# Output LayerNorm of a hybrid decoder layer: statistics moved from ScalarE sums to VectorE batch statistics, last block stored in four parts

**Profiler page.** One profiled execution on the slowest core, in us unless ns is written; L12 is line 12 of the kernel. 1 busy time (PEld: TensorE's weight loads), 2 busy tenths in 40 slices (PEclk: granted clock), 3 DMA queues, 4 the chain that ended last, 5 costly groups with the idle time before them and its releaser, 6 DMA issues.

```text
span 2578.8 us, 33027 instructions; the slowest of 8 cores (2568.4 to 2578.8 us)
## 1 busy us (share of the span) xinstructions
PE 2360.1 (92%) x11560; PEld 1073.1 (42%) x11560; DVE 1294.3 (50%) x1686; ACT 899.9 (35%) x1517; POOL 170.6 (7%) x314
## 2 busy tenths in 40 slices
PE   1789998799989999999998999989999999999996
PEld 1533333344544444444444433333444444444442
DVE  5745555587764446311454545556777542111145
ACT  0215556555661013210330554556555210010033
POOL 0000000001000000011000000000000000100100
PEclk9889999899999999999998999989999999999998
DMA  8243432244438998766954433323443796654563
GB/s 217 53 83 53 75 61 48 41 71 69 69 53 193 224 205 169 130 108 95 243 183 107 81 59 63 65 45 54 74 71 67 174 230 142 118 95 74 87 207 115
DMA packets 93249, 281.77 MB, mean 109 GB/s; under 512 B 29312, under 2 KB 40192, under 8 KB 80272
## 3 DMA queue, kind: packets, MB, share of 16 engines
q0 software_dynamic: 44640, 159.40, 38.6%
q1 hardware_dynamic: 48448, 120.26, 14.2%
HBM read 390.74 MB, written 37.75 MB: 166 GB/s over the span
## 4 chain that ended last, share of the span: by engine, by line
PE 61%; DVE 16%; ACT 9%; issue 6%; DMA 5%; SPq 2%; DVEq 0%; ACTq 0%; POOL 0%; POOLq 0%
PE ps L424 61%; ACT s_all L398 8%; DVE s_all L412 8%; DMA s_all<-w_o 3%; DVE s_all L888 3%; DVE s_all L408 2%; SPq L533 2%; DVE s_all L401 2%; DMA s_all<-be_bc 1%; DVE s_all L415 1%; DVE s_all L475 1%; DMA s_all<-s_all 1%; ACT L381 1%; DMA s_all<-sink_rows 0%; PE ps L489 0%
## 5 line engine op out<-in xcount | busy, mean ns | idle before, releaser
L424 PE MATMUL ps<-s_all 128*128 128x512 bf16 (+6 forms) x11288 | 2343.1, 377 | 134.9 <-ACT s_all L398 55.4
L424 PEld LDWEIGHTS ps<-s_all 128*128 128x128 bf16 (+3 forms) x11288 | 1055.6, 100 | 1416.9 <-issue 343.3
L398 ACT ACTIVATE s_all<-ps,s_all 128x512 f32<-128x512 f32 (+2 forms) x432 | 255.3, 643 | 924.0 <-PE ps L424 778.1
L412 DVE SCALAR_TENSOR_TENSOR s_all<-s_all 128x1040 f32<-128x1040 f32 (+5 forms) x324 | 481.1, 1485 | 149.3 <-ACT s_all L398 111.7
L398 ACT ACTIVATE s_all<-s_all 128x512 f32<-128x512 f32 (+7 forms) x501 | 369.9, 739 | 439.8 <-DVE s_all L412 155.1
L412 DVE SCALAR_TENSOR_TENSOR s_all<-s_all,ps 128x512 f32<-128x512 f32 x128 | 87.5, 686 | 539.4 <-PE ps L424 538.7
L398 ACT ACTIVATE s_all<-ps 128x512 bf16<-128x512 f32 (+4 forms) x409 | 226.5, 622 | 296.0 <-PE ps L424 255.2
L401 DVE TENSOR_TENSOR s_all<-s_all 128x512 bf16<-128x512 f32 (+5 forms) x330 | 189.6, 584 | 229.1 <-ACT s_all L398 200.0
L412 DVE SCALAR_TENSOR_TENSOR s_all<-ps,s_all 128x512 f32<-128x512 f32 (+3 forms) x276 | 187.9, 723 | 86.2 <-DMA s_all<-r_s 45.9
L433 POOL DMA_DIRECT2D s_all<-w_in x196 | 109.4, 559 | 1779.2 <-PE ps L424 1753.4
L726 DVE TENSOR_TENSOR s_all<-s_all 128x1024 bf16<-128x1024 bf16 x124 | 85.4, 689 | 111.1 <-ACT s_all L398 111.1
(11 more groups left out here) (13 smaller groups left out, 102.7 us busy)
## 6 DMA issues: line engine op xcount, KB each, us to landing
s_all<-w_in POOLq DMA_DIRECT2D x196, 512.0 KB, 6.1
s_all<-x SPq DMA_DIRECT2D x32, 1024.0 KB, 8.5
s_all<-w_attn_out POOLq DMA_DIRECT2D x32, 512.0 KB, 6.9
s_all<-w_rnn_out POOLq DMA_DIRECT2D x32, 512.0 KB, 6.9
r_s<-s_all SPq DMA_DIRECT2D x16, 1024.0 KB, 6.2
s_all<-w_o POOLq DMA_DIRECT2D x32, 512.0 KB, 9.8
s_all<-r_s SPq DMA_DIRECT2D x16, 1024.0 KB, 6.6
out<-s_all SPq DMA_DIRECT2D x16, 1024.0 KB, 4.5
```

Source lines behind the costliest of these rows:

```text
L398: P.op("act", lambda e: e.activation(out=out, in_=in_, func=func, **kw), rd, wr)
L412: P.op("dve", lambda e: e.scalar_tensor_tensor(out=out, in0=a, scalar=s, in1=b, op0=op0, op1=op1), rd, [out])
L424: P.op("pe", lambda e: e.matmul(out, lhsT=lhsT, rhs=rhs, start=start, stop=stop), [lhsT, rhs], [out], signal=stop)
```

**Timings so far.**

| | before |
|---|---|
| time, median of 3 runs | 2665.57 us (2581.42 to 2734.97) |
| time of the profiled execution | 2580.33 us |
| its span, slowest core | 2578.8 us (cores 2568.4 to 2578.8) |
| PE busy | 2360.1 us, 92% |
| DVE busy | 1294.3 us, 50% |
| ACT busy | 899.9 us, 35% |
| chain that ended last | PE 61%, DVE 16%, ACT 9% |

**Reference program.**

```python
h = layer_norm(concat([meta, x]), ln_emb_g, ln_emb_b)
z = h @ w_in + b_in            # rnn x | rnn gate | q | k | v | attn gate | merge gates
y_a = (rg_lru(conv(xr)) * silu(gr)) @ w_rnn_out
y_b = (sliding_window_sink_attention(rope(q), rope(k), v) * silu(ga)) @ w_attn_out
mixed = sigmoid(g_A) * y_a + sigmoid(g_B) * y_b
out = mixed @ w_o + b_o
y = ALPHA * h + out
mu = y.mean(-1); var = ((y - mu) ** 2).mean(-1)
return (y - mu) * rsqrt(var + LN_EPS) * ln_g + ln_b      # meta tokens dropped
```

**Patch.** Each quarter's statistics are taken on VectorE by one batch-statistics operation right behind the residual addition, into six values per quarter, and `finalize` joins the four quarters by one aggregate operation. ScalarE's two sums, the buffers that took their unused outputs, and the five small operations on the sums are gone. The last block of the second pass is normalised quarter by quarter, and each quarter is stored on its own, in turn from SyncE's and ScalarE's queue. The buffers behind `sums` move by 128 bytes.

```diff
-    sums = [bump(f"sums{i}", [4, 2], F32) for i in range(3)]
-    sred = [bump(f"sred{i}", [2, 2], F32) for i in range(2)]
+    sums = [bump(f"sums{i}", [4, 6], F32) for i in range(3)]
...
-    jk = [sb(f"jk{i}", [512], BF16, F0 + 32768 + 1024 * i) for i in range(2)]
...
             stt(y, zb, 0.5, y, ALU.mult, ALU.add)
-            s = sums[tb % 3]
-            act(jk[0], y, AF.Identity, accum=s[:, cg, 0:1])
-            act(jk[1], y, AF.Square, accum=s[:, cg, 1:2])
+            s = sums[tb % 3][:, cg, :]
+            P.op("dve", lambda e: e.bn_stats(out=s, in_=y), [y], [s])
 
         def finalize(tb):
-            s, r, m = sums[tb % 3], sred[tb % 2], smean[tb % 2]
+            s, m = sums[tb % 3], smean[tb % 2]
             y = ry[tb % 3]
-            tt(r[:], s[:, 0:2, :], s[:, 2:4, :], ALU.add)
-            tt(m[:, 0:2], r[:, 0, :], r[:, 1, :], ALU.add)
-            ts(m[:, 0:2], m[:, 0:2], 1.0 / D, None, ALU.mult)
-            tt(m[:, 2:3], m[:, 0:1], m[:, 0:1], ALU.mult)
-            tt(m[:, 1:2], m[:, 1:2], m[:, 2:3], ALU.subtract)
+            mv = m[:, 0:2]
+            P.op("dve", lambda e: e.bn_aggr(out=mv, in_=s.rearrange("p a b -> p (a b)")), [s], [mv])
             sums_to_rstd(None, m[:, 1:2], m[:, 3:4])
-            stt(y[:], y[:], m[:, 0:1], LG[:], ALU.subtract, ALU.mult)
-            stt(y[:], y[:], m[:, 3:4], LB[:], ALU.mult, ALU.add)
             b = 8 * ps + tb
-            store("sp", f"out{tb % 3}", out_d[b * 128:b * 128 + 128, :], y[:])
+            nh = 4 if ps == 1 and tb == 7 else 1
+            for h in range(nh):
+                c0, c1 = D * h // nh, D * (h + 1) // nh
+                v = y[:, c0:c1]
+                stt(v, v, m[:, 0:1], LG[:, c0:c1], ALU.subtract, ALU.mult)
+                stt(v, v, m[:, 3:4], LB[:, c0:c1], ALU.mult, ALU.add)
+                store(("sp", "act")[h % 2], f"out{tb % 3}" + "_" * h, out_d[b * 128:b * 128 + 128, c0:c1], v)
             if tb + 3 < 8:
                 ld_r(tb + 3)
```

**Effect.** About level: a run takes 0.41% less time than it did.

| | before | after |
|---|---|---|
| median of 22 runs | 2580.65 us | 2569.16 us |
| ratio after / before | | 0.9959, 95% interval 0.9947 to 0.9971 |
| median span of the eight cores, profiled execution | 2572.5 us | 2561.6 us |
| wait of TensorE at the hand-over, cores 0 to 7 | 12.4, 13.5, 12.3, 13.4, 12.6, 14.0, 13.5, 12.3 | 8.4, 5.6, 6.1, 8.2, 6.9, 5.9, 12.1, 6.2 |
| from the last residual addition to the end, cores 0 to 7 | 21.1, 22.3, 21.1, 21.4, 21.1, 21.2, 21.1, 21.2 | 19.3, 19.3, 19.4, 19.3, 19.3, 19.3, 19.3, 19.3 |

The kernel is 0.41% faster (0.29 to 0.53%), 10.6 us of 2580. Some executions of either kernel run with a die at a lower clock and take 2.67 to 2.93 ms; the ratio leaves them out, the medians in the table do not (they differ by 11.5 us), and they are why the first three runs of before had a median of 2665.57 us.

What follows compares the result with a forecast made beforehand. TensorE was taken to set the pace in the output stage, so savings count only at two seams: about 4 us at the hand-over and 4.5 at the end, about 8 us off 2666, giving 2658 us, range 2570 to 2695.

Steps and rivals of the forecast that it cites:

- The base: Level of the kernel before that the forecast started from: 2666 us, with about 8 us, 0.3%, to come off.
- The hand-over to the second pass: Last block of the first pass: VectorE finishes sooner, the cosine table is issued sooner; estimated 4 us less, 2 to 7.
- 2 us a block: Output stage: ScalarE wait of 3.83 us goes, four statistics cost 2.7 us, five small operations become one; about 2 us.
- The end: Last block of the second pass: shorter wait, fewer small operations, quarter stores; together about 4.5 us less.
- the wait for ScalarE: At the kernel's end: 2.75 us wait becomes one 0.68 us statistic; with five small operations made one, 3 us less.
- The quarter operations: Last block of the second pass: eight quarter operations take perhaps 0.5 us more than the 4.80 us of two whole ones.
- The landing of the last quarter: Final store: the last quarter lands after perhaps 2.5 us, where the 1024 KB store lands after 4.5 us.
- The strongest way to a slower kernel: Output stage: VectorE falls behind, TensorE stalls 3 us in each of 16 blocks, about 2714 us; slower by over 2%: 0.03.

**Why the prediction missed its range, and where its mechanism held.**

**The main cause of the outcome.** The kernel is 10.6 us faster (ratio 0.9959, 0.9947 to 0.9971), and most of it comes from the first pass. In the last four blocks of its output stage VectorE is late; its cycle per block of 128 tokens fell from 12.46 to 11.35 us, 4.9 us over these blocks. So the rope tables of the second pass are issued earlier and TensorE resumes 6.6 us earlier on the median core, after a wait of 6.5 us instead of 13.0. With the batch statistics in the first pass alone the kernel took 8.8 us less (ratio 0.9966); with about 1 us of VectorE work put back into each block of that pass, the change's ratio went from 0.9959 to 0.9995 (0.997 to 1.002).

**The base was wrong, and that is what put the time out of the range.** The prediction subtracted 8 us from 2665.57 us and said 2658, with a range of 2570 to 2695 us; the change measured 2569.16. The 2665.57 was the middle of three runs that lay 154 us apart; 22 runs of the same kernel gave 2580.65, and the profiled execution stood at 2580.33 in the table. The step that failed is taking the median of three widely spread runs as the level of the kernel, where the lowest run and the profiled execution agreed within 1.1 us (2581.42 and 2580.33). That is 85 of the 89 us by which the forecast missed; the same sum on 2580.65 is 2572.7 us. The rest is the size of the gain, 8 us for 11.5 by the medians. The lower edge of the range was missed by only 0.8 us. It lay 11.4 us under the lowest of the three runs, about the largest gain that the prediction's own terms allowed (7 us at the hand-over, 4.5 at the end), and the level of 22 runs lies 0.8 us below that run.

**The hand-over to the second pass was the right place, with too small a middle value.** The prediction gave it about 4 us (2 to 7); it measured 6.6 us (TensorE resumes at 1354.5 instead of 1361.1 on the median core), and 5.4 us with the statistics in the first pass alone. The mechanism is the one it named: VectorE's wait for ScalarE's sums goes, four statistics come in, five small operations become one, and the cosine table's load behind the last store is issued earlier. It put the saving at 2 us a block and let earlier blocks hand on part of it. Measured, it is 1.11 us a block and 1.48 in the last. The wait was 3.47 us in the late blocks, not the 3.83 of the last, and the statistics with their gaps took 3.26, not 2.7, so almost all of the saving, 0.96 us, is that of the small operations. Four blocks hand it on, 4.9 us; what the blocks before them saved was mostly lost in the wait for the fifth block's residual load.

**The end was sized too large, 4.5 us for 1.85.** The prediction took the wait for ScalarE, 2.75 us, from the slowest core, where ScalarE was two quarters behind. On core 0 and five others that wait was 1.58 us; on core 0 the way from the last addition to normalising shortened by 1.62 us, not 3. The quarter operations were put at 0.5 us more and cost 1.37 (6.17 us for 4.80). The landing of the last quarter was right, 2.4 us for a predicted 2.5, where the last whole block took 4.5; but the time behind the last normalising operation fell by 1.50 us, not 2. So the four parts cancel: the four-part store alone gave a ratio of 1.0006 (0.9993 to 1.0019), and without it the change's end is 18.9 us instead of 19.3.

Two rules of the Trainium skill bear on these two terms. The page "VectorE: DVE Perf Modes", section "The TRN2 errata — SBUF-src ops pay a fixed extra latency per instruction", says that a large tile pays that latency once and many small tiles pay it each time; the traces agree, four quarters of a pass over the block cost more than the whole. The page "DMA: Bandwidth & Descriptors", section "Anatomy of one DMA — SWDGE (gpsimd) path", gives a transfer a fixed cost of about 2.0 us beside the time of its bytes; the traces agree in kind, since a quarter of the bytes took 2.4 us where the whole took 4.5 us on core 0, much more than a quarter of it. That section is on GpSimd's path, these stores were issued from SyncE and ScalarE.

**The strongest way to a slower kernel did not happen.** It had VectorE falling behind TensorE, about 11.5 us of work against 13.7 a block. The work is 11.35 us, and from 1240 to 1340 us, in the output stage of the first pass, TensorE was busy 98.83 us after (core 6), 98.33 before (core 1).

**What stays open.** The hand-over and the end make 8.4 us on the median core; the median span fell by 10.9. The prediction put the time between them at nothing, and it shortened by 1.8 us (from TensorE's resumption to the last residual addition, 1189.6 us before, 1187.8 after). Of this, 1.3 us lies in the recurrent branch of the second pass, which the change does not edit. There TensorE waits seven times for VectorE, and three of these waits fell from 1.6 to 1.7 us to the 1.25 us of the others. From the first wait to the last it is 196.5 to 196.6 us on every core of the kernel before and of the one with the four-part store alone, and 195.2 to 195.4 us on every core of the four kernels with the statistics. The buffers behind the statistics also move by 128 bytes or more in all four, and that was not tried by itself, so the cause of this 1.3 us is not shown. The other 0.5 us, and the 0.7 us by which medians of stretches do not add up to that of the span, are not traced to a cause either.

**What to carry to other kernels.**

Where two parts of a program meet, ask which engine arrives late and how long its cycle per block is. A microsecond saved there counts once per block, even if the engine's busy time goes up, but only from the last point on at which that engine waits for something else, here the fifth block's residual load. Cut the last store into parts only after adding up the fixed price of the smaller operations ahead of it: here 1.4 us paid for 1.5. And fix the level of a kernel from runs that agree, and the size of a wait from several cores, not from the slowest one alone.

**What the runs showed of the hardware.**

A scalar-tensor-tensor operation on 128x512 f32 from SBUF took 749 ns in the last block after, where one on 128x2048 took 2.35 us: eight of the small ones, with their gaps, 6.17 us for two large ones in 4.80.

How long a rope table of 512 KB takes to land went with its distance from a weight load of 512 KB on GpSimd's queue. In the traces of all six kernels (48 cores) the cosine table took 8.8 to 11.2 us on the nine cores where that load had been issued 1.0 to 2.1 us ahead of it, and 5.5 to 8.3 us on the other 39. Where both were issued within 0.6 us of each other (three cores) it was the sine table behind it that took long, 9.8 to 11.5 us; core 6 of the changed kernel is one of them (6.6 and 10.7 us, the weight load 10.3). The table follows VectorE's last block, so an earlier VectorE also moves it against that load: after, it was issued 0.6 to 3.0 us ahead of the load on all eight cores, before, 1.8 to 4.2 us behind it. This is read from the traces; no run moved the load by itself.
